# One encoder layer on one core: stick-breaking scores and sigmoids counted by head instead of by pair of heads

## The chip, the core and the metric

The kernel runs on one core of a Trainium2 chip. The metric is the device time of the whole kernel in microseconds (us); the span of a profiled execution is given beside it. Engines are called by their names: TensorE (PE, and PEld for its weight loads), VectorE (DVE), ScalarE (ACT), GpSimd (POOL), SyncE (SP).

## What is computed

One layer over 1024 frames of width 1024: an input projection, three groups side by side (stick-breaking attention, a recurrent block, sliding-window attention), each group normalised, one output projection, and an MLP. The change touches the stick-breaking attention, which has four heads of width 64:

```python
z = jnp.einsum('bhqd,bhkd->bhqk', qi, kf) * scale          # qi: a block of 128 queries
before = kpos[None, :] < qpos[:, None]
log_beta = jax.nn.log_sigmoid(z)
log_1m = jnp.where(before, jax.nn.log_sigmoid(-z), 0.0)
tail = lax.cumsum(log_1m, axis=3, reverse=True) - log_1m
w = jnp.where(before, jnp.exp(log_beta + tail), 0.0)
out = jnp.einsum('bhqk,bhkd->bhqd', w, vf)
```

The group outputs are normalised (`rms_norm(o_a, ga)`, `rms_norm(o_b, gb)`, `rms_norm(o_c, gc)`) and multiplied by `w_out`.

## The kernel before

All work of the layer is written out by hand, one instruction stream per engine, with semaphores between them. TensorE carries the input projections, then the attention stage that matters here, then the output projection and the MLP. Large products are three passes (`three_passes`, lines 702, 704 and 706) over operands split in a high and a low part.

**Units and heads.** The stick-breaking attention is cut in 16 units, `UNITS`: two pairs of heads, and for each pair the eight query blocks t = 7, 6, ..., 0 of 128 rows. A unit holds two heads, so there are 32 head-steps n = 2u + a. A head-step of block t reads 128(t + 1) keys, so units 0 and 8 are the widest (1024 keys) and units 7 and 15 the narrowest (128 keys). The two heads of a pair lie in the two halves of the partitions of `sq_t` and `sk_t`, rows 0 to 63 and 64 to 127.

**The steps of one head-step.** TensorE makes the scores into PSUM (`scores`, line 917; head a uses banks 2a and 2a + 1). ScalarE makes two sigmoids of them (`weights`: line 1293 into `sb_r`, line 1297 into `sb_w`). GpSimd masks the block on the diagonal (line 675). VectorE scans `sb_r` backward and multiplies (`stick`: lines 1836 and 1842). TensorE turns the weights block by block (`head_turn`, line 871), ScalarE copies them back (`turned_copies`, line 1309), and TensorE multiplies them with the values (`weighted`, line 942, into bank 6).

**What sets the order.** On TensorE the loop over units is: turn head 2u, weight the values of unit u-1, the first half of a row of the output projection, scores of unit u+2, turn head 2u+1, the second half of the row. The row of the output projection (`recurrent_out`, six of the three-pass matmuls in each half) is there in the twelve units of `FILL_UNITS` = 0 to 5 and 8 to 13. Units 6 and 7 have none; unit 6 ends with `group_sums(1, 7, ...)`, sixteen matmul records of one column each (line 784). ScalarE runs `weights(n + 3)` and then `turned_copies(n)`, and takes a finished output row with `recurrent_row` (line 1269) at the start of the next unit. `scores(u)` waits until both sigmoids of both heads of unit u-1 are made, and `weights` of either head waits for one signal per unit that comes when both heads' scores are there.

**Group variance and table.** VectorE turns the column sums of the window group into a variance (`group_variance(1, 7)`, line 1625) after `stick(15)`; TensorE's output row of unit 8 waits for it. ScalarE loads the table for logarithm and exponential (line 1365) after `turned_copies(29)`; the heads 30 and 31 are copied after it.

Of the kernel before, what the change touches and what calls it, by code (L numbers as in the profile page):

```python
# [23 lines left out]
P = 128  # L24
BANK = 512
S = 1024
D = 1024
HEAD = 64
# [61 lines left out]
def encoder_layer(nc, x, w_in, lru_wa, lru_wx, swa_sinks, rel_bias, w_out, g_post_mix, w_ff_in,  # L90
# [4 lines left out]
    with ExitStack() as ctx:  # L95
# [16 lines left out]
        def sem(name):  # L112
            return ctx.enter_context(nc.semaphore(name))
# [85 lines left out]
        ps = ctx.enter_context(nc.psum_tensor("ps", [P, 8, BANK], F32))  # L199
# [38 lines left out]
        win_scores, win_max, win_exp, win_probs = (  # L238
            sem("win_scores"), sem("win_max"), sem("win_exp"), sem("win_probs"))
        turned_ready, turned_copied = sem("turned_ready"), sem("turned_copied")  # L240
        win_out, win_copied = sem("win_out"), sem("win_copied")
        z_ready, left_ready, beta_ready, beta_masked = (
            sem("z_ready"), sem("left_ready"), sem("beta_ready"), sem("beta_masked"))
# [39 lines left out]
        sq_t = [y[:, 0, :], y[:, 1, :]]  # L283
        sk_t = [y[:, 2, :], y[:, 3, :]]
# [95 lines left out]
        UNITS = [(p, t) for p in range(2) for t in reversed(range(TOK))]  # L380
        HEADS = 2 * len(UNITS)
        CHAIN = 4
        LEAD = 3

        def keys(n):
            return P * (UNITS[n // 2][1] + 1)
# [3 lines left out]
        def pieces(n):  # L390
            return -(-keys(n) // BANK)

        def win_piece(h, c=0):
            return 2 * h + c

        def piece(n, c=0):
            return 8 + sum(pieces(m) for m in range(n)) + c
# [4 lines left out]
        def turned_slot(i):  # L402

            return wt_slots[i % 3]
# [6 lines left out]
        SUM_UNIT, SPLIT_HEADS = 6, (7, 21)  # L411
        MIX_HEADS = (17, 19)

        def row_of(u):
            return WINDOW_ROWS + FILL_UNITS.index(u)

        def bank_out(n):

            return 7 if n < N_EARLY else 4 + (n - N_EARLY + 3) % 4
# [279 lines left out]
        def _(pe):  # L699
# [113 lines left out]
            for half in range(HALVES):  # L813
                first_granule(half)
                if half == 0:
                    pe.wait_ge(rel_loaded, 32)
                    nc.tensor.matmul(ps[0:4, 4, 0:REL_SPAN + 1], rel_c[0:REL_BUCKETS, :], onehot_c,
                                     start=True, stop=True).then_inc(rel_summed, 1)
            for g in range(1, N_IN):
                pe.wait_ge(w_lo_ready, 2 * (g + 1))  # L820
                for half in range(HALVES):
                    for n in range(2):
# [10 lines left out]
                        if f == 8:  # L833
# [3 lines left out]
                                             start=True, stop=True).then_inc(band_ready, 1)  # L837
# [64 lines left out]
                            turned_slot(2 * kv + a)[:, at_query], start=True, stop=True)  # L902
                mm.then_inc(win_out, 1)

            def scores(u):

                p, t = UNITS[u]
                if u == 0:
                    pe.wait_ge(win_max, 4)
                else:  # L910
                    pe.wait_ge(left_ready, 2 * u)
                    pe.wait_ge(beta_ready, 2 * u)
                for c in range(pieces(2 * u)):
                    cols = slice(BANK * c, min(BANK * (c + 1), keys(2 * u)))
                    for a in range(2):
                        rows = slice(HEAD * a, HEAD * (a + 1))
                        mm = nc.tensor.matmul(ps[:, 2 * a + c, 0:cols.stop - cols.start],  # L917
                                              sq_t[p][rows, P * t:P * (t + 1)],
                                              sk_t[p][rows, cols], start=True, stop=True)
                mm.then_inc(z_ready, 1)  # L920

            def head_turn(n):
# [7 lines left out]
            def weighted(u):  # L930

                p, t = UNITS[u]
                if u == 0:
                    pe.wait_ge(v_copied, 4)
                pe.wait_ge(turned_copied, piece(2 * u + 2))
                if u == 0:
                    pe.wait_ge(win_copied, 4)
                elif u % CHAIN == 0:
                    pe.wait_ge(o_copied, u // CHAIN)
                for j in range(t + 1):  # L940
                    for a in range(2):
                        mm = nc.tensor.matmul(  # L942
                            ps[HEAD * a:HEAD * (a + 1), 6, P * (t % 4):P * (t % 4 + 1)],
                            vtok[:, j, P * p + HEAD * a:P * p + HEAD * (a + 1)],
                            turned_slot(2 * u + a + 4)[:, P * j:P * (j + 1)],
                            start=j == 0, stop=j == t, skip_group_check=True)
                mm.then_inc(pv_done, 1)

            def recurrent_out(n, ks=range(OUT_K)):

                g, s = divmod(n, TOK)
                if s == 0 and ks[0] == 0:
                    pe.wait_ge(w_lo_ready, 2 * (N_IN + g + 1))
                if ks[0]:
                    pass
                elif n == 0:
                    pe.wait_ge(mix_lo, 4)
                    pe.wait_ge(turned_copied, 4)
                elif n < N_EARLY:
                    pe.wait_ge(row_copied, n)  # L960
                    if n == row_of(FILL_UNITS[6]):
                        pe.wait_ge(grp_var, 2)
                elif n == N_EARLY:
                    pe.wait_ge(row_copied, N_EARLY)
                else:
                    pe.wait_ge(turned_copied, piece(HEADS))
                mm = token_major((N_IN + g) % 2, f_hi, f_lo, s, ks, bank_out(n))
                if ks[-1] == OUT_K - 1:
                    mm.then_inc(y_ready, 1)
# [9 lines left out]
            window_out(0, 1)  # L979
            turn_v(1)  # L980
            scores(0)
            recurrent_out(1)
            window_turn(2)
            window_turn(3)
            scores(1)
            window_out(1, 0)
            window_out(1, 1)
            for u in range(len(UNITS)):
                head_turn(2 * u)
                if u:  # L990
                    weighted(u - 1)
                if u in FILL_UNITS:
                    recurrent_out(row_of(u), range(2))
                if u + 2 < len(UNITS):
                    scores(u + 2)
                head_turn(2 * u + 1)
                if u in FILL_UNITS:
                    recurrent_out(row_of(u), range(2, OUT_K))
                if u == SUM_UNIT:
                    pe.wait_ge(row_copied, row_of(FILL_UNITS[6]))  # L1000
                    group_sums(1, 7, win_sq[:, 0, :])
# [22 lines left out]
            for e, (s, g) in enumerate(OUT_ORDER):  # L1024
                n = 2 * TOK + 2 * e
# [72 lines left out]
        def _(act):  # L1098
# [187 lines left out]
            def weights(n):  # L1286

                u, a = divmod(n, 2)
                act.wait_ge(z_ready, u + 1)
                z = ps[:, 2 * a:2 * a + 2, :].rearrange("p b n -> p (b n)")[:, 0:keys(n)]  # L1290
                if n >= 3:
                    act.wait_ge(w_ready, n - 2)
                nc.scalar.activation(sb_r[n % 3][:, 0:keys(n)], z, ACT.Sigmoid, scale=-1.0)\  # L1293
                    .then_inc(left_ready, 1)
                if n >= 2:
                    act.wait_ge(turned_ready, win_piece(n + 1) if n < 4 else piece(n - 3))
                nc.scalar.activation(sb_w[:, n % 4, 0:keys(n)], z, ACT.Sigmoid)\  # L1297
                    .then_inc(beta_ready, 1)
# [45 lines left out]
            for n in range(HEADS):  # L1344
                u, a = divmod(n, 2)
                if a == 0 and u - 1 in FILL_UNITS:
                    recurrent_row(row_of(u - 1))
                if n + LEAD < HEADS:
                    weights(n + LEAD)
                turned_copies(n)  # L1350
                if a == 0 and u and u % CHAIN == 0:
                    output_copy(u // CHAIN - 1)
                if n in (3, 5):
                    act.wait_ge(win_copied, 4)
                    k = (n - 3) // 2
                    nc.scalar.activation(win_sq[:, k, :], o_t[6 + k], ACT.Square)\
                        .then_inc(grp_sq, 1)
                if n in MIX_HEADS:
                    round_group(6 + MIX_HEADS.index(n), 2 + MIX_HEADS.index(n))
                if n == SPLIT_HEADS[0]:  # L1360
                    split_hi(N_IN + 1, (N_IN + 1) % 2)
                if n == SPLIT_HEADS[1]:
                    split_hi(N_IN + 2, N_IN % 2)
                if n + LEAD == HEADS:
                    nc.scalar.preload_act_table_set("natural_log_exp_and_others")
            output_copy(len(UNITS) // CHAIN - 1)
            group_rsqrt(1)

# [215 lines left out]
        def _(dve):  # L1584
# [280 lines left out]
            for n in range(HEADS):  # L1865
                u, a = divmod(n, 2)
                stick(n)
                if n - 4 in MIX_HEADS:
                    k = MIX_HEADS.index(n - 4)
                    rest_group(4 + k, 6 + k, act_hi, act_lo, 2 + k)  # L1870
                if n == SPLIT_HEADS[0] + 1:
                    split_lo(N_IN + 1, (N_IN + 1) % 2)
                if n == SPLIT_HEADS[1] + 2:
                    split_lo(N_IN + 2, N_IN % 2)
                if a and u == SUM_UNIT + 1:
                    group_variance(1, 7)
            left = list(range(N_EARLY, 2 * TOK))
            for k in range(2):
# [305 lines left out]
```

## Time and profile before

| what | value |
|---|---|
| time, median of 3 runs | 1051.22 us (1049.55 to 1052.12) |
| time of the profiled execution | 1051.91 us |
| its span | 1050.2 us |
| TensorE, VectorE, ScalarE, GpSimd busy | 96%, 76%, 54%, 9% of the span |
| the stick-breaking stage | about 243 to 354 us |
| TensorE, VectorE, ScalarE busy in 243 to 354 us | 104.7, 77.8, 79.6 us of 111 |

Busy time is summed over records. Start times are in us from the start of the span. A record of a matmul is longer than the distance to the next one's start, as matmuls are pipelined; the distance from start to start is what TensorE's time is made of. A matmul on plain float32 data leaves two records, one per pass.

### The profile page before, as it was taken

The page shows a single profiled execution, that of the slowest core. Times are in us where ns is not written, and L with a number is a line of the kernel's source. Part 1 is how long each engine was busy: PE and PEld are TensorE (multiplying, and loading weights), DVE is VectorE, ACT ScalarE, POOL GpSimd, SP SyncE. Part 2 cuts the span into 40 slices and gives each one's busy share as a digit, 9 for nine tenths or more (in the row PEclk, how much of TensorE's full clock was granted, in tenths as well). Part 3 has the DMA queues.
Part 4 walks back from the last instruction along what each step waited for, and adds up shares of the span by engine and source line. Part 5 has one row for each costly group of instructions (what it writes and reads, how often), then busy time and mean ns, then how long its engine had stood idle before and what let it go on. Part 6 is the DMA issues. An engine that isn't in the chain of part 4 may idle for free.

```text
span 1050.2 us, 12436 instructions
## 1 busy us (share of the span) xinstructions
PE 1013.0 (96%) x4966; PEld 818.7 (78%) x4966; DVE 799.6 (76%) x750; ACT 569.7 (54%) x749; POOL 92.4 (9%) x71
## 2 busy tenths in 40 slices
PE   8999999998999999999999999999999999999992
PEld 6878777886757787788788888788888788888782
DVE  6237659698577579877878867998777998768998
ACT  6423532658758536677663557343566434565453
POOL 0013213021312143000000000000000000000000
PEclk9999999999989999999999999999999999999997
DMA  9421111200001544013012021031031031043003
GB/s 326 148 63 41 41 41 41 81 1 1 23 20 41 181 173 169 1 42 119 1 57 104 1 98 64 1 108 52 1 120 41 1 120 41 1 169 152 1 1 160
DMA packets 38657, 74.65 MB, mean 71 GB/s; under 512 B 3236, under 2 KB 12744, under 8 KB 38600
## 3 DMA queue, kind: packets, MB, share of 16 engines
q1 hardware_dynamic: 38600, 73.86, 20.2%
q8 instruction: 40, 0.66, 0.3%
q14 instruction: 17, 0.14, 0.0%
HBM read 65.46 MB, written 8.39 MB: 70 GB/s over the span
## 4 chain that ended last, share of the span: by engine, by line
PE 87%; DVE 5%; ACT 4%; issue 2%; DMA 1%; SPq 1%; ACTq 0%; DVEq 0%
PE ps L702 27%; PE ps L706 26%; PE ps L704 26%; PE ps L917 2%; PE ps L871 2%; PE ps L942 1%; PE ps L775 1%; DMA xt<-in_x_turned 1%; ACT work L1125 1%; DVE out_gained L2044 1%; DVE y L1997 1%; DVE y L2102 1%; ACT sb_w L1297 1%; PE ps L806 1%; ACT sb_r L1293 0%
## 5 line engine op out<-in xcount | busy, mean ns | idle before, releaser
L702 PE MATMUL ps<-a_op,b_op 128*128 128x512 f32 x448 | 175.5, 392 | 3.0 <-ACT ut L1402 1.1
L702 PE MATMUL ps<-b_op,a_op 128*128 128x512 f32 x448 | 174.7, 390 | 3.9 <-issue 3.9
L706 PE MATMUL ps<-a_op,b_op 128*128 128x512 f32 x448 | 174.4, 389 | 0.0
L706 PE MATMUL ps<-b_op,a_op 128*128 128x512 f32 x448 | 174.3, 389 | 0.0
L704 PE MATMUL ps<-a_op,b_op 128*128 128x512 f32 x448 | 174.3, 389 | 0.0
L704 PE MATMUL ps<-b_op,a_op 128*128 128x512 f32 x448 | 174.3, 389 | 0.0
L1451 ACT CAST a_op<-f 128x1024 fp32r<-128x1024 f32 x56 | 58.8, 1049 | 113.2 <-PE ps L706 73.1
L1954 DVE TENSOR_TENSOR b_op<-wq,b_op 128x1024 fp32r<-128x1024 f32 x96 | 116.9, 1217 | 0.0
L702 PE MATMUL ps<-act_hi,w_hi 128*128 128x512 f32 x288 | 114.6, 398 | 2.0 <-DVE act_lo L1639 1.0
L706 PE MATMUL ps<-act_hi,w_lo 128*128 128x512 f32 x288 | 112.1, 389 | 0.0
L704 PE MATMUL ps<-act_lo,w_hi 128*128 128x512 f32 x288 | 112.1, 389 | 0.0
L1943 DVE TENSOR_TENSOR a_op<-f,a_op 128x1024 fp32r<-128x1024 f32 x56 | 68.4, 1222 | 48.6 <-ACT a_op L1451 48.6
L1459 ACT CAST b_op<-wq 128x1024 fp32r<-128x1024 f32 x96 | 100.7, 1049 | 4.2 <-DVE y L1893 4.2
L702 PEld LDWEIGHTS ps<-b_op,a_op 128*128 128x128 f32 x448 | 84.1, 188 | 22.8 <-issue 5.4
L702 PEld LDWEIGHTS ps<-a_op,b_op 128*128 128x128 f32 x448 | 84.1, 188 | 21.1 <-issue 2.9
L706 PEld LDWEIGHTS ps<-b_op,a_op 128*128 128x128 f32 x448 | 84.1, 188 | 17.7
L706 PEld LDWEIGHTS ps<-a_op,b_op 128*128 128x128 f32 x448 | 84.1, 188 | 17.7
L704 PEld LDWEIGHTS ps<-b_op,a_op 128*128 128x128 f32 x448 | 84.1, 188 | 17.2
L704 PEld LDWEIGHTS ps<-a_op,b_op 128*128 128x128 f32 x448 | 84.1, 188 | 16.9
L1451 ACT CAST a_op<-ut 128x1024 fp32r<-128x1024 f32 x32 | 33.6, 1051 | 74.4 <-PE ps L706 74.4
L702 PEld LDWEIGHTS ps<-act_hi,w_hi 128*128 128x128 f32 x288 | 54.1, 188 | 16.1 <-issue 2.6
L704 PEld LDWEIGHTS ps<-act_lo,w_hi 128*128 128x128 f32 x288 | 54.1, 188 | 11.8 <-issue 1.0
(218 smaller groups left out, 1680.3 us busy)
## 6 DMA issues: line engine op xcount, KB each, us to landing
wq<-in_w_ff_in SPq DMA_DIRECT2D x16, 1024.0 KB, 5.4
wq<-in_w_ff_out SPq DMA_DIRECT2D x16, 1024.0 KB, 5.1
stage<-in_w_in SPq DMA_DIRECT2D x16, 512.0 KB, 4.7
y<-in_x SPq DMA_DIRECT2D x4, 1024.0 KB, 12.9
stage<-in_w_out SPq DMA_DIRECT2D x8, 512.0 KB, 3.9
h_spill<-y SPq DMA_DIRECT2D x8, 512.0 KB, 2.7
h_back<-h_spill SPq DMA_DIRECT2D x2, 2048.0 KB, 11.9
out<-y SPq DMA_DIRECT2D x8, 512.0 KB, 2.7
```

The source lines that it names most:

```text
L702: nc.tensor.matmul(dst, stat[0], mov[0], start=first, stop=False, skip_group_check=chained)
L704: nc.tensor.matmul(dst, stat[0], mov[1], start=False, stop=False, skip_group_check=chained)
L706: return nc.tensor.matmul(dst, stat[1], mov[0], start=False, stop=last, skip_group_check=chained)
L775: mm = nc.tensor.matmul(ps[:, 4 + 2 * m + half, :], gate_w[:, m, c, :], work[:, 0, BANK * half:BANK * (half + 1)], start=True, stop=True)
L806: mm = nc.tensor.matmul(ps[CHUNK * e:CHUNK * (e + 1), b + i // 4, P * (i % 4) + off:P * (i % 4 + 1)], qt[rows, CHUNK * c:CHUNK * (c + 1)], ...
L871: mm = nc.tensor.transpose(ps[:, piece_bank(i), P * b:P * (b + 1)], c[:, P * b:P * (b + 1)], ident[:, :])
L917: mm = nc.tensor.matmul(ps[:, 2 * a + c, 0:cols.stop - cols.start], sq_t[p][rows, P * t:P * (t + 1)], sk_t[p][rows, cols], start=True, sto ...
L942: mm = nc.tensor.matmul(ps[HEAD * a:HEAD * (a + 1), 6, P * (t % 4):P * (t % 4 + 1)], vtok[:, j, P * p + HEAD * a:P * p + HEAD * (a + 1)], ...
L1451: nc.scalar.copy(a_op[:, (half + 2) % A_SLOTS, 0], src).then_inc(a_hi_ready, 1)
L1459: nc.scalar.copy(b_op[:, (half + 3) % B_SLOTS, 0], src).then_inc(b_hi_ready, 1)
L1943: nc.vector.tensor_tensor(slot[:, 1], a_source(*divmod(n, PRODUCTS), kk), slot[:, 0].bitcast(F32), ALU.subtract)\
L1954: nc.vector.tensor_tensor(slot[:, 1], src, slot[:, 0].bitcast(F32), ALU.subtract).then_inc(b_lo_ready, 1)
```

## The change

Scores are made head by head. `scores(n)` makes one head-step, waits for the two sigmoids of head n-2 alone (counts `n - 1`), and gives a signal of its own, for which `weights(n)` waits. In the loop over units the head 2u+4 stands ahead of the first half of the output row and the head 2u+5 behind it, where both stood before. VectorE takes the group variance after `stick(16)` instead of `stick(15)`, and ScalarE loads the last table after `turned_copies(31)`.

```diff
-            def scores(u):
-
+            def scores(n):
+
+                u, a = divmod(n, 2)
                 p, t = UNITS[u]
                 if u == 0:
-                    pe.wait_ge(win_max, 4)
+                    pe.wait_ge(win_max, 3 + a)
                 else:
-                    pe.wait_ge(left_ready, 2 * u)
-                    pe.wait_ge(beta_ready, 2 * u)
-                for c in range(pieces(2 * u)):
-                    cols = slice(BANK * c, min(BANK * (c + 1), keys(2 * u)))
-                    for a in range(2):
-                        rows = slice(HEAD * a, HEAD * (a + 1))
-                        mm = nc.tensor.matmul(ps[:, 2 * a + c, 0:cols.stop - cols.start],
-                                              sq_t[p][rows, P * t:P * (t + 1)],
-                                              sk_t[p][rows, cols], start=True, stop=True)
+                    pe.wait_ge(left_ready, n - 1)
+                    pe.wait_ge(beta_ready, n - 1)
+                for c in range(pieces(n)):
+                    cols = slice(BANK * c, min(BANK * (c + 1), keys(n)))
+                    rows = slice(HEAD * a, HEAD * (a + 1))
+                    mm = nc.tensor.matmul(ps[:, 2 * a + c, 0:cols.stop - cols.start],
+                                          sq_t[p][rows, P * t:P * (t + 1)],
+                                          sk_t[p][rows, cols], start=True, stop=True)
                 mm.then_inc(z_ready, 1)
...
                 if u:
                     weighted(u - 1)
+                if u + 2 < len(UNITS):
+                    scores(2 * u + 4)
                 if u in FILL_UNITS:
                     recurrent_out(row_of(u), range(2))
                 if u + 2 < len(UNITS):
-                    scores(u + 2)
+                    scores(2 * u + 5)
                 head_turn(2 * u + 1)
...
-                act.wait_ge(z_ready, u + 1)
+                act.wait_ge(z_ready, n + 1)
...
-                if n + LEAD == HEADS:
-                    nc.scalar.preload_act_table_set("natural_log_exp_and_others")
+            nc.scalar.preload_act_table_set("natural_log_exp_and_others")
             output_copy(len(UNITS) // CHAIN - 1)
...
-                if a and u == SUM_UNIT + 1:
+                if n == 2 * SUM_UNIT + 4:
                     group_variance(1, 7)
```

TensorE in unit 2, a unit with an output row, before: the last pass of the half row, the scores of unit 4 (512 keys, two matmuls, one per head), the turns of head 5 and the second half row.

```order
L706 MATMUL ps<-w_hi,f_lo 128x512
L917 MATMUL ps<-y 128x512 x2
L871 MATMUL ps<-ident,sb_w 128x128 x6
L702 MATMUL ps<-w_hi,f_hi 128x512
L704 MATMUL ps<-w_lo,f_hi 128x512
L706 MATMUL ps<-w_hi,f_lo 128x512
```

And after:

```order
L942 MATMUL ps<-work,vtok 64x128 x14
L917 MATMUL ps<-y 128x512
L702 MATMUL ps<-w_hi,f_hi 128x512
L704 MATMUL ps<-w_lo,f_hi 128x512
L706 MATMUL ps<-w_hi,f_lo 128x512
L702 MATMUL ps<-w_hi,f_hi 128x512
L704 MATMUL ps<-w_lo,f_hi 128x512
L706 MATMUL ps<-w_hi,f_lo 128x512
L917 MATMUL ps<-y 128x512
L871 MATMUL ps<-ident,sb_w 128x128 x6
```

The two heads' matmuls stood side by side and now have six full-array passes between them.

TensorE in units 6 and 7, which have no output row, before: column sums, turn of head 14, values of unit 6, scores of unit 9, turns of heads 15 and 16.

```order
L784 MATMUL ps<-ones,win_sq 128x1 x8
L871 MATMUL ps<-ident,sb_w 128x128
L942 MATMUL ps<-work,vtok 64x128
L942 MATMUL ps<-rs_row,vtok 64x128
L942 MATMUL ps<-work,vtok 64x128
L942 MATMUL ps<-rs_row,vtok 64x128
L917 MATMUL ps<-y 128x512 x2
L917 MATMUL ps<-y 128x384 x2
L871 MATMUL ps<-ident,sb_w 128x128 x9
```

And after:

```order
L784 MATMUL ps<-ones,win_sq 128x1 x8
L871 MATMUL ps<-ident,sb_w 128x128
L942 MATMUL ps<-work,vtok 64x128
L942 MATMUL ps<-rs_row,vtok 64x128
L942 MATMUL ps<-work,vtok 64x128
L942 MATMUL ps<-rs_row,vtok 64x128
L917 MATMUL ps<-y 128x512
L917 MATMUL ps<-y 128x384
L917 MATMUL ps<-y 128x512
L917 MATMUL ps<-y 128x384
L871 MATMUL ps<-ident,sb_w 128x128 x9
```

Here nothing comes between the heads, but the order goes from head by head within a piece of 512 keys to piece by piece within a head.

ScalarE at the end of the stage, before (1309 copies turned weights, 1321 copies the output of a chain of units, 1365 loads the table):

```order
L1309 COPY rs_row<-ps 128x256
L1309 COPY work<-ps 128x256
L1365 ACT_TABLE_LOAD
L1309 COPY work<-ps 128x128
L1309 COPY rs_row<-ps 128x128
L1321 COPY work<-ps 128x512
```

And after, where the same lines are 4 further on, and the load is line 1368:

```order
L1313 COPY rs_row<-ps 128x256
L1313 COPY work<-ps 128x256
L1313 COPY work<-ps 128x128
L1313 COPY rs_row<-ps 128x128
L1368 ACT_TABLE_LOAD
L1325 COPY work<-ps 128x512
```

The load is now between the last copies and the output copy.

## Rows read from the trace of the kernel before

**Rows 1.** The page: busy time, share of the span, instructions.

```profile
PE 1013.0 (96%) x4966; PEld 818.7 (78%) x4966; DVE 799.6 (76%) x750; ACT 569.7 (54%) x749; POOL 92.4 (9%) x71
```

**Rows 2.** Stretches: length; busy PE, PEld, DVE, ACT, POOL; granted clock; DMA share, GB/s.

```profile
270.00:284.00 14.00, 14.00 (x109) 10.29 (x108) 5.65 (x6) 10.71 (x23) 5.35 (x6) 1.00 0.01 2
...
302.15:312.25 10.10, 8.29 (x31) 4.53 (x28) 9.84 (x7) 6.56 (x11) 2.49 (x3) 0.50 0.00 1
```

**Rows 3.** Waits of 240 to 370 us: who for whom, total, times, longest.

```profile
ACT sb_r L1293 <- PE ps L917: 23.7, 13, 3.4
...
PE ps L871 <- DVE sb_w L1842: 0.4, 1, 0.4
PE ps L702 <- ACT y L1269: 0.3, 1, 0.3
```

**Rows 4.** TensorE's timeline: start, length, line, what, [idle before, releaser].

```profile
258.81 1.56 PE L917 MATMUL ps<-y 64*128 64x512 f32 x8 [0.18 <-ACT sb_w L1297]
260.30 1.09 PE L871 MATMUL ps<-ident,sb_w 128*128 128x128 f32 x8
...
266.65 0.40 PE L706 MATMUL ps<-w_hi,f_lo 128*128 128x512 f32 x1
266.98 1.35 PE L917 MATMUL ps<-y 64*128 64x512 f32 x8
...
270.23 0.39 PE L706 MATMUL ps<-w_hi,f_lo 128*128 128x512 f32 x1
270.46 0.82 PE L871 MATMUL ps<-ident,sb_w 128*128 128x128 f32 x6
...
274.46 1.13 PE L917 MATMUL ps<-y 64*128 64x512 f32 x4
275.52 0.88 PE L871 MATMUL ps<-ident,sb_w 128*128 128x128 f32 x6
...
293.94 0.49 PE L917 MATMUL ps<-y 64*128 64x128 f32 x4
294.36 0.55 PE L871 MATMUL ps<-ident,sb_w 128*128 128x128 f32 x3
```

**Rows 5.** TensorE's weight loads inside one group of scores.

```profile
251.97 0.19 PEld L917 LDWEIGHTS ps<-y 64*128 64x128 f32 x2 [0.23 <-issue]
252.40 0.19 PEld L917 LDWEIGHTS ps<-y 64*128 64x128 f32 x2 [0.23 <-issue]
```

**Rows 6.** The chain that ended last: matmuls of the recurrent gates (512 columns).

```profile
73.48 3.43 PE ps L775 x8
```

**Rows 7.** Timeline around units 0 and 1.

```profile
250.44 1.07 PE L871 MATMUL ps<-ident,sb_w 128*128 128x128 f32 x8 [1.27 <-ACT rs_row L1278]
...
254.34 0.58 ACT L1283 COPY work<-ps 128x512 f32<-128x512 f32 x1 [2.00 <-PE ps L898]
```

**Rows 8.** Timeline of units 6 to 8, all engines.

```profile
297.51 1.99 PE L917 MATMUL ps<-y 64*128 64x512 f32 x8 [0.18 <-ACT sb_w L1297]
...
299.70 1.84 PE L784 MATMUL ps<-ones,win_sq 128*128 128x1 f32 x16
...
301.58 0.17 DVE L1625 TENSOR_SCALAR var<-ps 128x8 f32<-128x8 f32 x1 [3.45 <-PE ps L784]
301.61 1.06 ACT L1293 ACTIVATE sb_r<-ps 128x1024 f32<-128x1024 f32 x1
...
303.73 3.36 PE L917 MATMUL ps<-y 64*128 64x512 f32 x8 [1.09 <-ACT sb_w L1297]
307.01 1.33 PE L871 MATMUL ps<-ident,sb_w 128*128 128x128 f32 x5
...
314.55 1.09 PE L871 MATMUL ps<-ident,sb_w 128*128 128x128 f32 x8
```

**Rows 9.** Timeline at the end of the stage.

```profile
352.45 0.33 PE L871 MATMUL ps<-ident,sb_w 128*128 128x128 f32 x1
353.61 0.32 PE L942 MATMUL ps<-work,vtok 128*64 128x128 f32 x1 [0.83 <-ACT rs_row L1309]
```

More of the change, by code:

```diff
@@ L981, in _ @@
             scores(0)
+            scores(1)
             recurrent_out(1)
@@ L984, in _ @@
             window_turn(3)
-            scores(1)
+            scores(2)
+            scores(3)
             window_out(1, 0)
```

## The prediction, made before the changed kernel was run

> **What bounds the kernel now.** The page comes first: TensorE is busy 96% of the span, no other engine above 76% [rows 1]. A share over the whole span does not tell which engine sets the pace of one stage, so the stretches of the attention stage come next. In 270 to 284 us, units with an output row, TensorE is busy 14.00 of 14.00 us and ScalarE 10.71 [rows 2]. The list of waits then shows what looks like the opposite: ScalarE stood 23.7 us in 13 waits for scores [rows 3]. The reader is to weigh the two against each other. A wait of an engine that is not the bound costs nothing, and in these units TensorE itself hardly waits: 0.4 us once for VectorE and 0.3 us once for a row copy [rows 3], 0.18 us once for a sigmoid [rows 4]. So in the twelve units with an output row each matmul that is added is paid in full. Only from unit 6 to unit 8 is it otherwise: there TensorE stands 1.09 us before the scores of unit 9, VectorE 3.45 us for the column sums [rows 8], and the granted clock is 0.50 from 302.15 to 312.25 us [rows 2], that is 1.2 of 2.4 GHz. These three things are what the change can win back.
>
> **What a group of scores costs.** The timeline of TensorE gives the distance from a group's first matmul to the next work: 1.49 us for a pair of heads with 768 keys (258.81 to 260.30), 1.06 with 512 (274.46 to 275.52), 0.42 with 128 (293.94 to 294.36) [rows 4]. That is 0.213 us for each block of 128 keys and 0.2 us beside it. The other sizes follow: 1.28 for 640 keys, 0.85 for 384, 0.63 for 256. A pass that comes before scores is 0.33 us long to the next start (266.65 to 266.98), one before turned weights 0.23 (270.23 to 270.46) [rows 4], so each group has another 0.1 us in front.
>
> Do two heads cost the same as one? Each row of the weight loads has two instructions, one per head, and the next two come 0.43 us later [rows 5]: both heads' passes of 512 columns run side by side, in the two halves of the rows. The recurrent gates' full-array passes of 512 columns, eight of them in 3.43 us, also take 0.43 us each [rows 6]. So a pass takes as long for 64 rows twice as for 128 rows once. No row shows one head alone. From below it could cost half of the pair's, from above the whole. I take the whole, since the full array and the pair agree, which says that columns set the time and rows don't.
> The Trainium skill says it outright for a lone matmul on few rows (TensorE: Matmul & The Clock Gate, section "Why this matters for your kernels"): "K=32 single mm = same time as K=128; gain is tile concurrency". By that rule the sum below stands as it is; by the lower end alone it would be near nothing.
>
> **The change part by part**, against the profiled execution's own 1051.91 us.
>
> 1. Units with an output row. In each the head 2u+4 now stands ahead of six passes and the head 2u+5 behind them, so nothing of the two can overlap: one more group per unit. For units 0 to 5 the scores are for t = 5 to 0: 1.49 + 1.28 + 1.06 + 0.85 + 0.63 + 0.42 = 5.73 us, and again for units 8 to 13. Unit 8's 1.49 is counted in step 4, so 11.46 - 1.49 = 9.97. With 0.1 us in front of 11 groups: +11.1 us. What hides it: nothing, TensorE is full. From below, with only bare passes (0.213 a block), 7.8.
> 2. Waits in these units that the later TensorE swallows: 0.18 + 0.4 + 0.3 [rows 3, 4]: -0.9 us.
> 3. Units 0 and 1, at the start. Heads 0 and 1 stand next to each other, but as piece, piece, piece, piece: the second head can only run beside the first one's last piece. Four slots of 0.43 become six, +0.85 us; if the two passes of a matmul stay in order it is seven (+1.3), if the halves of the array take their queues freely it is four (0). I take six. For heads 0 and 1 this is hidden: TensorE waits 1.27 us for a copy soon after [rows 7]. If that cover were gone it would be 0.85 more. For heads 2 and 3 it is on the path, since ScalarE waits 2.00 us for the matmuls behind them [rows 7]: +0.85 us.
> 4. Units 6 to 8, on the clock of the trace before. The scores of unit 8 start at 297.51 [rows 8]; without the 0.2 us wait, 297.3. Six slots and 0.2 make 2.8: 300.1. Head 16's scores are there after four slots, 299.2, and its sigmoids, 0.91 apart (1.06 long, overlapping) [rows 8], end at 301.0, as before; head 17's follow at 301.3 to 303.1. TensorE goes on with a turn and the column sums (1.84 long, 1.7 to the next start) to 302.0, a turn and the values of unit 6 to 302.9. Here it stood until 303.73 [rows 8], because the pair needed both heads' sigmoids; now head 18 needs only head 16's, which are done. Its scores and head 19's, 2.55 us at full clock with 6 slots, end at 305.4 and not at 307.01 [rows 8]. The turns of heads 15 and 16 then wait for ScalarE's copy behind the sigmoids of head 18 until about 307.0, values to 307.2, scores of head 20 to 308.8, half a row (six passes of 0.23, 0.1 for the change-over) to 310.3, scores of head 21 to 311.9. The turn of head 17 stood at 314.55 [rows 8]: -2.6 us, with unit 8's added scores inside. The moved group variance is part of this: VectorE's scan of head 16 stood behind it until 301.6 [rows 8] and can start at about 300.1. Behind the moved variance (0.17 us) waits only TensorE's output row of unit 8, at 308.8, and the variance is made at about 303.8; hidden.
> 5. The table load. TensorE stands 0.83 us before its last values, for a copy [rows 9], and the order of ScalarE has the table load ahead of that copy. Without it: turned weights at 352.45, their record of 0.33 us, a copy of one block (my estimate, 0.3 us), then values at about 353.0 instead of 353.61: -0.65 us. The load now stands before the output copy, on which TensorE does not wait for 24 passes of 0.23 us (5.5 us).
>
> Sum: 11.1 - 0.9 + 0.85 - 2.6 - 0.65 = +7.8 us. The profiled execution is 0.7 us above the median of the runs, so the forecast is 1051.2 + 7.8 = **1059.0 us**. In other words, about 15.3 us of new TensorE time (11.1 + 0.85 + 0.85 in each of units 6 and 7, and 1.6 in unit 8) against 7.5 us won.
>
> **The rivals.**
> - The clock falls again. Before it fell at 302.1 TensorE had from 299.7 one-column matmuls and a few short groups [rows 8]. The change puts 0.85 us more of scores ahead of them and takes the wait behind them away, which speaks against a fall; but the lone heads fill only half of the rows, and the one-column matmuls stay. A fall of the same 10.2 us would catch about 9 us of TensorE work: some 4.5 us more, 1063.5 us.
> - A lone head costs half of a pair. Then 7.6 of the 15.3 us are left, against 7.5 won: 1051.3 us, no change. For it speaks only that no row shows a lone head; against it the gates' passes [rows 6]. The change then would not do what it does in TensorE's time, and only the waits would move.
> - ScalarE's waits were the real pace, and the kernel gets faster. The mechanism: the lone head's passes run beside the output row's passes or are otherwise free, and the earlier sigmoids give step 2, 4 and 5 alone, 7.5 us: 1043.7 us. It decides from the point at which a lone head costs less than half. Against it: 14.00 of 14.00 us [rows 2], and the output row's passes use all 128 rows.
>
> **How the numbers follow.** Likeliest, with the clock held: 0.66. The clock falls: 0.20. No change: 0.08. Faster: 0.06. The first two are both slower by over 0.3% (3.2 us, which is about what a measurement of this kernel can tell from no change). In the first, the lower bounds of steps 1 and 3 give 7.8 and 0 instead of 11.1 and 0.85, that is 1054.9; the upper one of step 3, in its four places with the clock held, 1060.3. The fallen clock adds 4.5: 1064.8. The range is 1054.5 to 1065, which leaves out mainly the last two cases. Slower 0.85, same 0.09 (with the edge of the first case), faster 0.06.
>
> **What would show it.** In the profile after: the group of matmuls at the scores' line must still have 96 records, but start in 28 places instead of 16; in a unit with an output row a lone head of 768 keys must take 1.49 us to the next work (0.75 would make the second rival right). ScalarE's 23.7 us of waits for scores should shrink although the time grows. In the stretch of units 6 to 8 the granted clock should be 1.00 and VectorE should no longer wait 3.45 us. The last values should follow the last turn after about 0.5 us. The MLP should be moved as a whole and not change its length. The forecast is wrong if TensorE has idle time in the units with an output row, or if the clock falls in another place, where half-filled scores stand beside narrow matmuls.

## The result

The changed kernel takes 1057.66 us (median of 7 runs, 1056.77 to 1064.42), the kernel before 1049.55 us (median of 7 runs): ratio 1.008, 95% interval 1.0062 to 1.0097. It is slower by about 8 us. The forecast was 1059.0 in 1054.5 to 1065.

The same kernel does not take the same time in every execution, and the mean granted clock goes with it. In the 53 executions made beside the experiments the kernel before took 1048.0 to 1049.6 us where the mean was 0.993 (12 runs), 1049.4 to 1051.9 where it was 0.989 to 0.992 (24 runs), and 1051.4 to 1053.3 where it was 0.987 or 0.988 (17 runs); its profiled execution (1051.9 us, 0.988) belongs to the last group. The changed kernel took 1056.8 to 1057.7 us at 0.992 or 0.993 (4 runs), 1058.8 at 0.991, 1060.5 at 0.989 and 1064.4 at 0.984. The medians at 0.992 and 0.993 there, and at 0.993 before, differ by 1057.0 - 1048.5 = 8.5 us: this is what the change costs at about equal clock. The two profiled executions differ by only 5.7 us of span; the clock fell in the attention stage in the one and not in the other, and that this is the reason is worked out below. No mean is 1.000, because in every profile of this study the clock is 0.50 for the last 14 to 17 us, behind the last matmul, where it costs TensorE nothing.

The page of the changed kernel: span 1055.9 us, the engine line, and the granted clock in 40 slices.

```profile
span 1055.9 us, 12451 instructions
...
PE 1021.7 (97%) x4966; PEld 823.0 (78%) x4966; DVE 799.9 (76%) x750; ACT 570.5 (54%) x749; POOL 95.8 (9%) x71
...
PEclk9999999999999999999999999999999999999996
```

TensorE's busy time grew by 8.7 us against [rows 1], VectorE's and ScalarE's by less than 1 us, and GpSimd's, which bounds nothing here, by 3.4. The timeline of TensorE in unit 1 (two heads of 640 keys, with the output row's six passes between them; columns as in [rows 4]):

```profile
267.18 1.34 PE L917 MATMUL ps<-y 64*128 64x512 f32 x4
268.45 0.50 PE L702 MATMUL ps<-w_hi,f_hi 128*128 128x512 f32 x1
...
269.71 0.40 PE L706 MATMUL ps<-w_hi,f_lo 128*128 128x512 f32 x1
270.04 1.34 PE L917 MATMUL ps<-y 64*128 64x512 f32 x4
271.31 0.98 PE L871 MATMUL ps<-ident,sb_w 128*128 128x128 f32 x7
```

One head has four records instead of eight, and takes 1.27 us (267.18 to 268.45, 270.04 to 271.31). That is the price of a pair by the prediction's rule (1.28, from [rows 4]), and the pair measures 1.29 in the experiment below. The Trainium skill's rule for a lone matmul on few rows, quoted in the prediction (TensorE: Matmul & The Clock Gate, section "Why this matters for your kernels"), compares it with one on all rows. The trace agrees that a lone head saves nothing, with 1.27 us for one head and 1.29 for two; the comparison with 128 rows comes below. The other lone groups measure 1.48, 1.05, 0.84, 0.63 and 0.42 us. The waits in 240 to 380 us (who for whom, total, times, longest):

```profile
DVE sb_r L1839 <- ACT sb_r L1297: 19.7, 10, 3.5
ACT work L1313 <- PE ps L871: 14.4, 8, 2.2
...
ACT rs_row L1313 <- PE ps L871: 8.8, 5, 2.2
...
ACT sb_r L1297 <- PE ps L917: 5.7, 9, 1.6
```

ScalarE's waits for scores fell from 23.7 us [rows 3] to 5.7, as meant, and 23.2 us of waits for turned weights (14.4 and 8.8, against 0.2 before) took their place. The neighbouring heads of units 1, 8 and 9, and the turn that follows:

```profile
251.79 1.78 PE L917 MATMUL ps<-y 64*128 64x512 f32 x8
253.50 0.27 PE L898 MATMUL ps<-rs_row,cvshift 128*64 128x64 f32 x1
...
302.54 2.20 PE L917 MATMUL ps<-y 64*128 64x512 f32 x8
304.67 0.44 PE L871 MATMUL ps<-ident,sb_w 128*128 128x128 f32 x2
304.94 1.84 PE L784 MATMUL ps<-ones,win_sq 128*128 128x1 f32 x16
306.65 0.31 PE L871 MATMUL ps<-ident,sb_w 128*128 128x128 f32 x1
...
307.47 3.01 PE L917 MATMUL ps<-y 64*128 64x512 f32 x8
310.42 1.45 PE L871 MATMUL ps<-ident,sb_w 128*128 128x128 f32 x9
...
316.73 1.09 PE L871 MATMUL ps<-ident,sb_w 128*128 128x128 f32 x8
...
358.55 0.33 PE L871 MATMUL ps<-ident,sb_w 128*128 128x128 f32 x1
359.29 0.32 PE L942 MATMUL ps<-work,vtok 128*64 128x128 f32 x1 [0.41 <-ACT rs_row L1313]
```

Unit 1's group is 1.71 us, as it was for the alternating pair: it kept its four slots. The second group of 1024 keys, 2.13 us, has a short wait in it; the one at 307.47 starts 0.8 us after the turn of head 14 and holds the wait for head 17's sigmoids, whose record ends at 308.6. The last values follow the last turn after 0.74 us instead of 1.16 [rows 9].

From the turn of head 12 to that of head 17, before and after (columns as in [rows 2]):

```profile
296.14:314.55 18.41, 16.35 (x86) 9.64 (x84) 13.38 (x11) 10.46 (x18) 3.09 (x5) 0.72 0.00 0
301.42:316.73 15.31, 15.28 (x86) 9.42 (x84) 11.58 (x10) 11.98 (x20) 5.90 (x6) 1.00 0.00 1
```

### The profile page after: what moved, and what is told of

The parts are those of the page before. It is cut to its first block, busy times and chain, and to the rows that moved or that the text cites. A ratio compares the mean times of both kernels' runs of the same rounds, so it can differ in the third digit from the quotient of the medians.

```text
span 1055.9 us, 12451 instructions
## 1 busy us (share of the span) xinstructions
PE 1021.7 (97%) x4966; PEld 823.0 (78%) x4966; DVE 799.9 (76%) x750; ACT 570.5 (54%) x749; POOL 95.8 (9%) x71
## 4 chain that ended last, share of the span: by engine, by line
PE 89%; DVE 5%; ACT 3%; issue 1%; DMA 1%; SPq 1%; ACTq 0%; DVEq 0%
PE ps L702 27%; PE ps L706 26%; PE ps L704 26%; PE ps L917 3%; PE ps L871 2%; PE ps L942 2%; PE ps L775 1%; DMA xt<-in_x_turned 1%; ACT work L1129 1%; DVE out_gained L2047 1%; DVE y L2000 1%; DVE y L2105 1%; PE ps L806 1%; PE ps L784 0%; DVE w_lo L1599 0%
```

## The experiments

The ratios are to runs of the kernel before on the same chip; that kernel's median was 1049.98 us in the first four and 1050.28 us in the last four. The changed kernel (1057.66 us) was timed beside a median of 1049.55, so a difference to it can be off by some 0.7 us.

**Neighbours again.** Only the place of head 2u+4's scores is put back.

```diff
-                if u + 2 < len(UNITS):
-                    scores(2 * u + 4)
                 if u in FILL_UNITS:
                     recurrent_out(row_of(u), range(2))
                 if u + 2 < len(UNITS):
+                    scores(2 * u + 4)
                     scores(2 * u + 5)
```

> The changed kernel with one thing put back: in the units with an output row the scores of both heads stand together behind the first half row, still head by head, with a signal and a wait for each head. Theory A (the lost pairing of the two halves of the array costs the time, 11.4 us in 12 groups, and two neighbouring heads still run side by side although they are issued one after the other, as in units 0 and 1 of the changed kernel, where four slots were seen): each pair group is 1.49 to 0.42 us again, the kernel is 9 to 11 us faster than the changed one (1046.5 to 1048.5) and 1 to 3 us faster than before. Theory B (the time is lost by the finer signals and waits, not by the array): the time stays near 1057. Theory C (neighbours are paired only where pieces alternate): four-slot groups become six or seven, 1051 to 1053.

1048.2 us (12 runs), ratio 0.9977 to before (0.9967 to 0.9987), 9.5 us under the changed kernel. In its trace the group of unit 1 has eight records again and takes 1.29 us:

```profile
266.11 1.36 PE L917 MATMUL ps<-y 64*128 64x512 f32 x8
267.40 0.98 PE L871 MATMUL ps<-ident,sb_w 128*128 128x128 f32 x7
```

Yet ScalarE waits 18.7 us for scores there (first row of its waits):

```profile
ACT sb_r L1296 <- PE ps L917: 18.7, 13, 2.6
```

So the kernel with more than three times the waits of ScalarE is the faster one by 9.5 us. Theory A holds. B falls, as the finer signals and waits are all still there, and C falls, as the group takes what an alternating pair takes: neighbours issued head by head share the array.

**The two moves alone.**

```diff
-                if a and u == SUM_UNIT + 1:
+                if n == 2 * SUM_UNIT + 4:
...
-                if n + LEAD == HEADS:
-                    nc.scalar.preload_act_table_set("natural_log_exp_and_others")
+            nc.scalar.preload_act_table_set("natural_log_exp_and_others")
```

> The kernel before with only the two moves, group variance behind head 16 and table load behind the last copy; scores stay paired and counted by pair. Theory A: the last values come 0.4 us earlier and head 16's scan starts up to 1.1 us earlier, but TensorE waits for sigmoids and not for the scan there, so 0.4 to 1.5 us faster than before. Theory B, by which the moves and not the scores made the loss: 3 or more us slower than before. If the clock falls in units 6 to 8 as in the kernel before, the granted clock reads 0.988.

1049.35 us (12 runs), ratio 0.9996 (0.9987 to 1.0005): no difference that the runs can show. The four runs at 0.993 gave 1048.1 to 1048.3 against 1048.0 to 1049.6 before. Theory B falls. The trace confirms the table's 0.4 us (the last values 0.74 us after the last turn). The clock falls here as well, for 3.4 us.

**All 128 rows.** The scores of a head are taken over both heads' rows, so the kernel leaves out the separation of the two heads and its values are others; number and width of the instructions are the same.

```diff
-                    rows = slice(HEAD * a, HEAD * (a + 1))
+                    rows = slice(0, P)
```

> The changed kernel, where each head's scores are made over all 128 rows of the operands instead of its own 64 (this sums two heads, so the attention's values are other ones; number and width of all instructions are the same). Theory A (columns set the time of a pass, rows don't): lone groups take the same 1.48, 1.27, 1.05, 0.84, 0.63, 0.42 us, and only units 0, 1, 8 and 9, where neighbours share the array in the changed kernel, grow by four slots of 0.43 or 0.32 us, of which units 1, 8 and 9 may be on the path: 1 to 4 us slower than the changed kernel. Theory B (a lone head on 64 rows is cheaper per pass than a full array): lone groups grow too, 6 us or more slower.

1053.94 us (5 runs): 3.7 us faster than the changed kernel, or 3.1 by the runs at 0.992 and 0.993, where both theories had it slower. The neighbours of unit 1, and TensorE further on, where the lone heads of 640 keys are:

```profile
251.44 3.17 PE L917 MATMUL ps<-y 128*128 128x512 f32 x8
254.54 0.27 PE L898 MATMUL ps<-rs_row,cvshift 128*64 128x64 f32 x1
...
267.46 1.35 PE L917 MATMUL ps<-y 128*128 128x512 f32 x4
268.56 0.48 PE L702 MATMUL ps<-w_hi,f_hi 128*128 128x512 f32 x1
...
269.81 0.39 PE L706 MATMUL ps<-w_hi,f_lo 128*128 128x512 f32 x1
270.04 1.24 PE L917 MATMUL ps<-y 128*128 128x512 f32 x4
271.12 0.93 PE L871 MATMUL ps<-ident,sb_w 128*128 128x128 f32 x7
```

The same head takes 1.10 and 1.08 us instead of 1.27, which is 640 keys at 0.213 per 128 (1.07) and nothing beside, and the last pass in front of it 0.23 instead of 0.33. Passes cost the same on 64 rows as on 128 (theory A's half of it), but the 0.2 us beside the passes and the 0.1 us in front go away with the 64 rows: they are the price of going from 128 rows to 64 and back, not of a group of scores as such. Counted to the second work behind the group, a first head is 0.20 us shorter and a second head, which follows a pass, 0.35. Over the 12 first and 12 second heads in the units with an output row that is some 6.5 us of TensorE time. Against it stand the neighbours, which can't share the array any more (the group of unit 1 took 3.10 us instead of 1.71). The Trainium skill has this rule (TensorEngine Tiling, section "Key Properties"): changing the tiling mode, not just the tile, drains the engine. The trace agrees with a cost for the change, 0.20 to 0.35 us in and out.

**Variance back.**

```diff
-                if n == 2 * SUM_UNIT + 4:
+                if a and u == SUM_UNIT + 1:
```

> The changed kernel with the group variance back behind head 15. VectorE waits for the column sums again before head 16's scan (about 1 us later than in the changed kernel). Theory A: TensorE turns head 16 only about 2 us after its weights are there in the changed kernel, so the delay of the scan is half hidden: 0 to 1.5 us slower than the changed kernel, not clear of noise. Theory B: VectorE is the bound of units 7 and 8 and the moved variance made most of the 3.1 us won there: 2 to 3 us slower.

1058.14 us (6 runs); its three runs at 0.993 gave 1057.0 to 1057.4, the changed kernel's at 0.992 and 0.993 1056.8 to 1057.7. The moved variance is worth nothing that shows, and theory B (2 to 3 us) falls.

**Counting by head alone.** Neighbours, with variance and table where they were (the diff is the `scores` and `weights` part of the change, with both calls behind the half row).

> The kernel before with only the counting by head (a signal and a wait for each head, pieces of one head in a row), both heads' scores standing together behind the first half row; variance and table load stay where they were. Theory A: TensorE's groups cost what they cost before, and the finer waits let head 18's scores start before head 17's sigmoids, so units 6 to 8 are 1 to 2 us shorter; the table's 0.4 us is missing against the kernel with neighbours and both moves (1048.2 us): 1047.5 to 1049.5. Theory B, that counting by head itself costs time (more waits on TensorE's queue): slower than before by 2 us or more.

1047.94 us (12 runs), ratio 0.9984 (0.9971 to 0.9998); its six runs at 0.992 or 0.993 gave 1046.6 to 1047.9. Counting by head is the useful part: about 1.5 us at equal clock, and by the medians 2.3, with an interval that nearly reaches 1. The traces show where a good part of it lies: from the start of unit 8's scores to that of unit 10's the kernel with neighbours again takes 11.22 us at the full clock, and the kernel with the two moves alone 13.95, of which the 3.4 us at the fallen clock can account for 1.7 at most. The rest was not traced.

**TensorE kept busy in unit 6.**

```diff
                     pe.wait_ge(row_copied, row_of(FILL_UNITS[6]))
+                    for k in range(OUT_K):
+                        whi, wlo = w_slot(w_hi, N_IN % 2, "out"), w_slot(w_lo, N_IN % 2, "out")
+                        three_passes(ps[:, 7, :], (f_hi[:, k, 0:P], f_lo[:, k, 0:P]),
+                                     (whi[:, k, :], wlo[:, k, :]), k == 0, k == OUT_K - 1)
                     group_sums(1, 7, win_sq[:, 0, :])
```

> The kernel before with twelve full-array passes of 512 columns (the operands of an output row, into a bank that is written over) put in front of the column sums in unit 6, 2.8 us of TensorE work that is done for nothing in a stretch where it later waits 1.1 us or more. Theory D (the granted clock falls at about 302 us because TensorE has little to do there, and the fall costs about 3 us): the clock reads 0.992 or more in every run, the runs no longer spread over 3 us, and the median is 0 to 1.5 us above the before runs that read 0.993 (1048.5), since 1.5 us or so of the added work isn't hidden. Theory E (the fall has nothing to do with what TensorE does there): clocks of 0.987 to 0.993 as before, and 2 to 3 us slower.

1050.06 us (12 runs), ratio 1.000 (0.999 to 1.0011), clocks 0.991 to 0.993. 2.8 us of needless work did not change the median by anything that shows. At equal clock (0.993) it costs 1.2 us, a median of 1049.7 against 1048.5; and none of its twelve runs read 0.990 or less, where 29 of the 53 runs of the kernel before did. The stretch where the clock had been 0.50 [rows 2], in this kernel (columns as there; from 290 to 330 us it never fell):

```profile
302.15:312.25 10.10, 9.03 (x60) 5.61 (x59) 8.38 (x6) 6.14 (x10) 3.11 (x3) 1.00 0.00 1
```

Theory D holds for the deep falls. It had 0.992 or more in every run, and two of the runs read 0.991 and took 1051.7 and 1052.0, so a short fall can probably still come (they have no profile); what decides from run to run was not tried.

**Neighbours ahead of the half row.** Both calls stand before `recurrent_out(row_of(u), range(2))`.

> As the kernel with neighbours behind the half row, but both heads' scores stand ahead of the first half row. Theory A: a change between work on 64 rows and the three-pass work costs TensorE about 0.1 us in front and 0.2 us behind; here the group follows the value products instead of a pass, which saves 0.1 us in 12 units, but the second head's bank is free only when ScalarE has made head 2u+3's sigmoids, which it does at about that time, so TensorE waits there up to 1 us in the units with the widest heads: between 1 us faster and 6 us slower than 1048.2. Theory B (order within the unit makes no difference once the heads are neighbours): same within 0.5 us.

1050.19 us (12 runs), 2 us above the neighbours behind the half row; about 1.6 us of it is left among the runs at 0.992 and 0.993. Theory A's range holds and theory B falls. The gain is there (the half row takes 1.49 us to the turns behind it, and 1.59 to scores), and so is the loss. TensorE in unit 0, ScalarE's last sigmoid of head 3, and the weight loads of the second head:

```profile
256.27 3.16 PE L917 MATMUL ps<-y 64*128 64x512 f32 x8
259.36 0.50 PE L702 MATMUL ps<-w_hi,f_hi 128*128 128x512 f32 x1
...
256.80 0.96 ACT L1300 ACTIVATE sb_w<-ps 128x896 f32<-128x896 f32 x1
...
257.87 0.29 PEld L917 LDWEIGHTS ps<-y 64*128 64x128 f32 x2 [0.45 <-issue]
```

The group takes 3.09 us instead of 1.49. The second head's banks are free only when head 3's sigmoid ends at 257.76; its passes start at 257.87, when the first head's are nearly over, and the two heads no longer run side by side. With the half row in front, that wait is covered.

**An output row moved to unit 7.** Neighbours, variance behind head 15, and

```diff
-        FILL_UNITS = (0, 1, 2, 3, 4, 5, 8, 9, 10, 11, 12, 13)
+        FILL_UNITS = (0, 1, 2, 3, 4, 7, 8, 9, 10, 11, 12, 13)
```

with the two waits that named the seventh such unit naming the sixth.

> Neighbours behind the half row, variance back behind head 15, and the output row that unit 5 computes moved to unit 7, where TensorE waits for sigmoids. Theory D: the twelve passes (2.8 us) leave a stretch that TensorE sets and go to one that ScalarE and VectorE set, and they keep the clock up: 1 to 2.5 us faster than 1048.2, no run with a clock under 0.991. Rival: ScalarE's row copy (0.7 us) and the wait for the variance take the gain back, 1048 to 1050.

1046.78 us (7 runs, 1045.66 to 1047.42), ratio 0.997 (0.9958 to 0.9982), clocks 0.991 to 0.993. It is the fastest of all, 3.5 us under the kernel before on the same chip and by the medians 10.9 under the changed one. Against the neighbours' kernel (1048.2) it is 1.4 us, inside theory D's range, and no run read under 0.991; against counting by head alone, timed on the same chip, it is 1.2 us, of which some 0.4 can be the table load, so the moved row by itself is worth about 1 us. Its rows where TensorE had waited:

```profile
298.85 0.31 PE L871 MATMUL ps<-ident,sb_w 128*128 128x128 f32 x1
299.80 0.50 PE L702 MATMUL ps<-w_hi,f_hi 128*128 128x512 f32 x1
...
301.39 1.78 PE L917 MATMUL ps<-y 64*128 64x512 f32 x8
303.10 0.33 PE L871 MATMUL ps<-ident,sb_w 128*128 128x128 f32 x1
303.18 0.48 PE L702 MATMUL ps<-w_hi,f_hi 128*128 128x512 f32 x1
```

The scores of unit 9, with half a row in front of them, take 1.71 us and no longer 2.95 with a wait inside.

## The prediction, step by step

The time and the main cause were as forecast: TensorE paid for lone heads in full. The terms of the sum were all mis-sized to some degree, one of them (step 3) by its mechanism. Four of the five put the time too high, by some 2.7 us together; the table load put it too low, by 0.2.

1. *Units with an output row, +11.1.* The groups were exact (1.48 to 0.42). The 0.1 us in front of each of the 11 was counted twice: the first head now follows the value products, whose last spacing is 0.20 us before scores as before a pass, and only the second follows a pass, as the pair did. Measured, 9.9. (The step's lower end, 36 blocks at 0.213 us, is 7.7 and not 7.8; nothing hangs on it.)
2. *Waits swallowed, -0.9.* By the starts, 0.2 us in unit 0, 0.4 and 0.4 in unit 4 and 0.3 in unit 11 went, and a turn in unit 0 became 0.2 longer: -1.1.
3. *Neighbours at the start, +0.85.* This step failed. Unit 1's group is 1.71 us, so the halves of the array take their work freely: the step's lower bound, 0, and not the six slots that I took. The same holds for the slots counted in step 4.
4. *Units 6 to 8, -2.6.* From the turn of head 12 to that of head 17: 18.41 us before, 15.31 after, -3.1 with unit 8's scores inside. The rows before hold the fallen clock (0.72 in this stretch), and I credited its 3 us to the change as a fixed gain. At equal clock little of it is left: the other terms make 9.9 - 1.1 - 0.4 + 0.4 = 8.8 us (the last 0.4 is explained below), and the whole change costs 8.5, which leaves 0.3 us won by my estimate. This is why the medians differ by 8 and the profiles by 5.7.
5. *Table load, -0.65.* Measured -0.42: the copy takes its record and the signals on both sides.

With 0.4 us by which the changed kernel reached the turn of head 0 later, 9.9 - 1.1 + 0 - 3.1 - 0.4 + 0.4 = 5.7, the difference of the spans. Against my 7.8 that is 2 us less. That the medians differ by 8.1 us, so close to 7.8, is partly luck: the terms that were too high made up for a gain from the clock that most executions do not have to give. The median of the kernel before turned out 1.7 us lower than that of the three runs shown, and the change 0.3 us larger than my 7.8, so that the absolute time came out 1.3 us under the forecast.

Of the signs named, the scores' line has its 96 records in 28 groups, a lone head of 768 keys takes 1.48 or 1.49 us, and the clock is 1.00 in units 6 to 8. VectorE no longer waits for the column sums, but it waits 2.93 and 2.20 us for sigmoids in that stretch. The last values follow after 0.74 us and not 0.5.

The rivals: the fallen clock, 1063.5 us at 0.20, is what three of the seven runs show to a degree (1058.8, 1060.5 and 1064.4). It is not a case beside the likeliest, but something each execution draws anew, and the kernel before draws it too. The slowest, with a mean of 0.984, must have had the low clock for longer than the 10.2 us forecast: some 18 us, estimated from the mean and the 16 us at the end of the profile. The half price is excluded by the lone groups. ScalarE's waits as the real pace is excluded by the neighbours' kernel, which waits 18.7 us and is faster.

Still open is what makes one execution keep the clock and the next lose it, and no profile shows the kernel before at the held clock.

## What to carry to other kernels

Before a pair of half-height matmuls is taken apart to signal earlier, look whether its records start together: each of the two alone then costs as much as both did, and where TensorE is full, the waits that this saves on another engine do not pay for it (18 us of them here). Finer signals and neighbouring issue go together: only so was the finer signal a gain here, of about 1.5 us. And compare profiles only at the same granted clock: here an execution with a fallen clock made a loss of 8.5 us look like 5.7.

## What the runs showed of the hardware

- Two float32 matmuls in different halves of the rows run side by side even if two matmuls of the same half are issued one after the other before them: 1.71 us for 896 keys of two heads issued so, 1.70 when the heads alternate.
- A change from 128-row passes to 64-row work and back cost 0.1 us in front and about 0.2 us beside the passes; without it, 640 keys took 1.08 us instead of 1.27.
- In the attention stage the granted clock fell to 0.50 for 3.4, 6.8 or 10.2 us in the profiled executions of four kernels of this study, each time within units 6 to 8, where TensorE had narrow matmuls and waits. It did not fall there in the two kernels that had full-array passes put into units 6 or 7, nor in the profile with scores on all 128 rows, whose five runs read 0.992 or 0.993. The profiles of the changed kernel and of two kernels with neighbours did not show it either, though other runs of them read 0.990 or less, so a single profile proves little.
